# Hybrid conformer and pooling block on eight cores: 95 instead of 71 weight groups as bf16 halves, branch products ahead of low halves

## The chip, the cores and the metric

The kernel runs on the 8 cores of one Trainium2 chip. The metric is the time of the slowest core in device microseconds. The changed kernel is compared with the kernel before by the medians of their runs.

## What is computed

One layer of a decoder trunk in float32, for 1024 tokens of 1024 channels. A combined projection of the normed tokens gives five parts: value and gate of a convolution branch, the input of a pooling branch, and two gates. Both branches are merged by the gates, projected and added to the tokens. A gated feed-forward part with a short convolution follows.

```python
proj = jnp.einsum("bsd,dc->bsc", rmsnorm(x, norm_mix[l]), w_in[l]) + b_in[l]
ya = conformer_conv_branch(conv_val, conv_gate, ...)   # GLU, 31 taps, layer norm, silu, (1024, 1024)
yb = pool_branch(pool_in, pool_w[l], pool_scale[l])    # trailing means over 2, 4, 8, 16, four (256, 256)
merged = sigmoid(gate_a) * ya + sigmoid(gate_b) * yb
x = x + jnp.einsum("bsd,de->bse", merged, mix_w_out[l])
x = x + gdfn(rmsnorm(x, norm_ffn[l]), ...)             # up (1024, 5632), 3 taps, gelu(a) * g, down (2816, 1024)
return rmsnorm(x, norm_final)
```

## The kernel before

Each core computes 128 of the 1024 tokens, with 32 tokens of halo ahead of them, and reads all weights itself. The weights come in 124 groups of 512 KB (128 x 1024 f32), in the order in which they are used; a step `n` is a group. `GROUPS` gives the kinds: steps 0 to 15 are gate and value (`g`, `v`) of the convolution branch in turn, 16 to 23 are `b` (gate of the pool branch), 24 to 31 `p` (pool input), 32 to 38 `a` (gate of the convolution branch), 39 and 40 `w` (the four pool maps), 41 is the last `a`, 42 to 49 `o` (output of the convolution branch), 50 to 57 `x` (the mix), and from 58 (`FFN_FROM`) two up groups `u` and one down group `d` alternate, the down group three pairs behind (`DOWN_LAG`).

A group is multiplied in one of two ways. A group in `NATIVE` (and every `g`, `v`, `w`) goes to TensorE in f32 straight from the ring `raw`: 8 matmuls for an output tile, each two records in the trace. A group in `SPLIT` is cut in two bf16 halves first: ScalarE copies it to `w_hi` (`high_half`, L323), VectorE subtracts that copy from `raw` to give `w_lo` (`lows`, L497), and TensorE makes three bf16 matmuls in place of each one (L751 to L753, for down groups L761 to L763). The other operand is kept in halves as well: `h_hi` and `h_lo`, `z_hi` and `z_lo` (L377, L565), `pr_hi` and `pr_lo` for products of the feed-forward part (L469, L731). 71 groups are split before.

All engines run programs that are written step by step, and each works in the order of its program. So where a low half stands among VectorE's other work is set by a table: `HI_STEP` and `LO_STEP` give for each split group the step in which the halves are made, from the leads `HI_AHEAD` and `LO_AHEAD`, from the ring of 13 pairs of halves (`RING`), and in the feed-forward part from leads that shrink from 7 to 3. Within a step of the branch stage VectorE does, in this order: the pooled difference (L523), `lows(n)`, the gated value of a `v` step (L531), a reduction over the 31 taps (L541; that of value tile m in the second step after its group), at step 25 (`DIFF_AT`) the subtraction of the mean (L546), at step 29 (`INV_AT`) reciprocal and scaling of the layer norm (L491, L553), the products of the pool branch with their gate (`YB_AT`, L559), and the low halves of z (L565).

The taps of a value tile are multiplied by ScalarE (12, L408) and GpSimd (19 in one instruction, L686). The layer norm goes through five engines: TensorE takes the mean over channels (L740) ahead of the first `p` group, VectorE subtracts, ScalarE squares (L360), GpSimd adds up (L698, L699), TensorE takes the variance (L740) ahead of the sixth `p` group, ScalarE takes the root (L332), VectorE the reciprocal, and ScalarE the swish (L369).

The ring `raw` holds 18 groups. SyncE issues the load of group n when group n - 18 is free: for a split group when its low half is done, for a native one when its matmuls are done. Both waits stand in one queue. A PSUM bank is taken again when its old tile is evicted: by the products of L559 for the pool maps, and the first `o` group takes the bank of the last map.

Of the kernel before, what the change touches and what calls it, by code (L numbers as in the profile page):

```python
# [14 lines left out]
KT = DM // P  # L15
# [6 lines left out]
N = TAIL + OWN  # L22
# [7 lines left out]
FT = D_FF // P  # L30
# [30 lines left out]

NATIVE_DOWNS = [c for c in range(FT - 2) if c % 2 == 0 or c in (7, 13)]
NATIVE = [AT[kind, c] for kind in "bp" for c in range(KT)] + [AT["x", c] for c in range(KT // 2)] + [AT["a", 0], AT["a", 1], AT["u", 5]] + [AT["d", c] for c in NATIVE_DOWNS]
SPLIT = [n for n, (kind, c) in enumerate(GROUPS) if kind in "bpaoxud" and n not in NATIVE]
NTH_SPLIT = {n: i for i, n in enumerate(SPLIT)}
SPLIT_DOWNS = [c for c in range(FT) if AT["d", c] in NTH_SPLIT]
# [2 lines left out]
RAW = 18  # L71
RING = 13

HI_AHEAD, LO_AHEAD = 9, 7
FR = 4
PR = 2
PR_LAG = 2
# [37 lines left out]
HI_STEP, LO_STEP = {}, {}  # L115
_hi, _lo = -NGROUPS, -NGROUPS
for _i, _g in enumerate(SPLIT):
    _hi = max(_hi, _g - lead(_g, HI_AHEAD, 3), SPLIT[_i - RING] + 1 if _i >= RING else _hi)
    _lo = max(_lo, _g - lead(_g, LO_AHEAD, 3) + (_g > FFN_FROM + 6), _hi)
    HI_STEP[_g], LO_STEP[_g] = _hi, _lo  # L120


# [28 lines left out]
def build(nc, x, par_in, gain_in, stream, out):  # L151
# [9 lines left out]
    with ctx:  # L161
# [57 lines left out]
        def place(o, w, a=0):  # L219
            return bank(BANK_OF[o], a, w)  # L220
# [96 lines left out]
        def _(act):  # L317
# [37 lines left out]
            for n, (kind, c) in enumerate(GROUPS[:MIX_FROM]):  # L355
# [14 lines left out]
                if n + 1 in Z_AT:  # L370

                    k0, k1 = QUARTERS[Z_AT.index(n + 1)]
                    if k0 == 0:

                        act.wait_ge(group_done, AT["a", 1] + 1)
                    act.wait_ge(z_done, k1)
                    act.activation(z_hi[:, k0:k1, :], z[:, k0:k1, :], ACT.Copy).then_inc(z_hi_done, 1)  # L377
                if kind in "gpba":
# [109 lines left out]
        def _(vec):  # L488
# [27 lines left out]
            vec.tensor_tensor(glu[:, 0, :], place(("v", 0), T), rstd[:, 0:T], ALU.mult).then_inc(v0_scaled, 1)  # L516

            for n, (kind, c) in enumerate(GROUPS[:MIX_FROM]):
                if n in POOLED_AT:
                    g = POOLED_AT.index(n)  # L520
                    pair = slice(2 * g, 2 * g + 2)
                    vec.wait_ge(sums_done, g + 1)
                    vec.scalar_tensor_tensor(pooled[:, pair, :], pooled[:, pair, :], 1.0 / WINDOWS[g],  # L523
                                             pool_in[:, pair, PLEAD:PT], ALU.mult, ALU.subtract).then_inc(pooled_done, 1)
# [23 lines left out]
                if n == INV_AT:  # L548
# [2 lines left out]
                    vec.wait_ge(ln_inv, 1)  # L551
                    for k0, k1 in HALVES:
                        vec.tensor_tensor(acc[:, k0:k1, :], acc[:, k0:k1, :], over_tiles(rstd[:, 0:N], k1 - k0), ALU.mult).then_inc(ln_n, 1)  # L553
                if n in YB_AT:

                    for m in range(*HALVES[YB_AT.index(n)]):
                        vec.wait_ge(group_done, AT["w", m // (KT // 2)] + 1)
                        vec.wait_ge(sgb_done, m + 1)
                        vec.scalar_tensor_tensor(sgb[:, m, :], place(("w", m // 2), N, m % 2 * N), par1("scale", m),  # L559
                                                 sgb[:, m, :], ALU.mult, ALU.mult).then_inc(yb_done, 1)  # L560
                if n in Z_AT:

                    k0, k1 = QUARTERS[Z_AT.index(n)]
# [171 lines left out]
        def _(pe):  # L735
# [100 lines left out]
            for n in range(MIX_FROM, FFN_FROM):  # L836
                kind, c = GROUPS[n]
                weights_ready(n)
                if kind == "o":
                    output_tile(n, (kind, c), (z_hi, z_lo), 0, quarter_ready(z_lo_done) if c == 0 else None)  # L840
                    continue
                if n in NTH_SPLIT:
                    output_tile(n, (kind, c), (mg_hi, mg_lo), 0, (lambda k: (mg_lo_done, k + 1)) if c == KT // 2 else None)
                else:
                    output_tile(n, (kind, c), [mg], 0, (lambda k: (mg_done, k + 1)) if c == 0 else None)
                if c >= STAT_LAG:
                    x1_tile(c - STAT_LAG)
# [95 lines left out]
```

## Time and profile before

| | |
|---|---|
| median of the runs | 231.81 us (2 runs, 231.74 to 231.88) |
| the profiled execution | 230.65 us |
| its span, slowest core | 228.9 us (cores 226.8 to 228.9) |
| TensorE busy in the span | 215.6 us, 94% |
| VectorE busy | 186.3 us, 81% |
| ScalarE busy | 167.4 us, 73% |
| GpSimd busy | 101.9 us, 45% |
| weights read | 66.56 MB, 293 GB/s over the span |

Times in the trace are microseconds from the start of the span of the slowest core. Matmuls are pipelined, so the duration of one (220 ns) is longer than its distance to the next (some 57 ns), and rates are read from start to start. In the page, PE is TensorE, DVE is VectorE, ACT is ScalarE, POOL is GpSimd.

### The profile page before, as it was taken

How to read it: one execution, taken by the hardware profiler on the slowest of the kernel's cores; microseconds unless marked ns; L12 is line 12 of the kernel's file. 1: busy time of each engine (PE TensorE's matmuls, PEld its weight loads, DVE VectorE, ACT ScalarE, POOL GpSimd, SP SyncE). 2: the span in 40 equal slices, each digit the busy share in tenths (PEclk: the TensorE clock that was granted, in tenths of full speed). 3: DMA queues.
4: the chain of work that ended last, by engine and by line, in shares of the span. 5: the costliest groups of instructions: out<-in, count | busy, mean ns of one | idle time of the engine just before them, and what ended most of it. 6: DMA issues, size and time to landing. Idle time of an engine off the chain costs nothing.

```text
span 228.9 us, 5848 instructions; the slowest of 8 cores (226.8 to 228.9 us)
## 1 busy us (share of the span) xinstructions
PE 215.6 (94%) x2304; PEld 192.1 (84%) x2304; DVE 186.3 (81%) x267; ACT 167.4 (73%) x354; POOL 101.9 (45%) x81
## 2 busy tenths in 40 slices
PE   8999999999899999499999899999999999999990
PEld 8899999999899999499998797787787677767740
DVE  0289999998735969937898989999997997899972
ACT  5187989988179999228669698779677776786773
POOL 0018999999069920013454024632363233234320
PEclk9999999999999999889999999999999999999999
DMA  6999999999999999999999999999999999991002
GB/s 150 276 335 329 342 347 340 347 304 313 306 334 344 342 345 335 319 296 334 332 346 342 328 336 290 324 300 364 321 353 344 338 290 306 348 320 77 3 0 92
DMA packets 18746, 67.45 MB, mean 295 GB/s; under 512 B 2080, under 2 KB 2080, under 8 KB 18720
## 3 DMA queue, kind: packets, MB, share of 16 engines
q1 hardware_dynamic: 18720, 67.09, 89.4%
q8 instruction: 18, 0.29, 0.5%
q14 instruction: 8, 0.07, 0.2%
HBM read 66.56 MB, written 0.52 MB: 293 GB/s over the span
## 4 chain that ended last, share of the span: by engine, by line
PE 39%; DVE 32%; POOL 12%; issue 6%; ACT 5%; DMA 3%; SPq 0%; DVEq 0%; ACTq 0%; POOLq 0%
DVE w_lo L497 18%; POOL shared L686 12%; PE ps L748 12%; PE ps L751 7%; PE ps L752 6%; PE ps L753 6%; PE ps L765 5%; DVE shared L626 5%; DMA raw<-in_stream 3%; DVE acc L541 2%; DVE rstd L491 1%; ACT w_hi L323 1%; PE ps L740 1%; PE ps L761 1%; PE ps L763 1%
## 5 line engine op out<-in xcount | busy, mean ns | idle before, releaser
L497 DVE TENSOR_TENSOR w_lo<-raw,w_hi 128x1024 bf16<-128x1024 f32 x71 | 88.1, 1256 | 5.6 <-ACT w_hi L323 5.5
L323 ACT ACTIVATE w_hi<-raw 128x1024 bf16<-128x1024 f32 x71 | 74.2, 1047 | 1.9 <-DMA raw<-in_stream 1.9
L751 PE MATMUL ps<-h_lo,w_hi 128*128 128x130 bf16 x368 | 64.2, 220 | 2.0 <-DVE w_lo L497 1.2
L748 PE MATMUL ps<-xg,raw 128*128 128x160 f32 (+2 forms) x512 | 64.7, 289 | 0.0
L748 PEld LDWEIGHTS ps<-xg,raw 128*128 128x128 f32 x512 | 64.4, 190 | 0.0
L753 PE MATMUL ps<-h_hi,w_lo 128*128 128x130 bf16 x368 | 64.1, 219 | 0.0
L752 PE MATMUL ps<-h_hi,w_hi 128*128 128x130 bf16 x368 | 64.1, 219 | 0.0
L724 POOL TENSOR_TENSOR shared<-shared 128x128 f32<-128x128 f32 x22 | 26.5, 1203 | 57.7 <-DVE shared L626 29.8
L686 POOL TENSOR_TENSOR shared<-glu,par 128x2470 f32<-128x2470 f32 x8 | 38.1, 4823 | 16.7 <-DVE glu L531 16.7
L751 PEld LDWEIGHTS ps<-h_lo,w_hi 128*128 128x128 bf16 x368 | 35.8, 97 | 8.6 <-DVE w_lo L497 5.3
L752 PEld LDWEIGHTS ps<-h_hi,w_hi 128*128 128x128 bf16 x368 | 35.9, 98 | 3.8 <-issue 3.6
L541 DVE TENSOR_REDUCE acc<-shared 128x130 f32<-128x4030 f32 x8 | 34.8, 4349 | 1.6 <-POOL shared L686 1.6
L753 PEld LDWEIGHTS ps<-h_hi,w_lo 128*128 128x128 bf16 x368 | 35.6, 97 | 0.0
L408 ACT ACTIVATE shared<-glu,par 128x130 f32<-128x130 f32 x96 | 32.7, 514 | 3.4 <-DVE glu L531 3.1
L626 DVE SCALAR_TENSOR_TENSOR shared<-ps,par,shared 128x128 f32<-128x128 f32 x82 | 28.3, 348 | 6.2 <-ACT shared L454 4.8
L454 ACT ACTIVATE shared<-ps,par 128x128 f32<-128x128 f32 x41 | 18.4, 451 | 12.2 <-PE ps L753 12.2
L765 PE MATMUL ps<-raw,shared 128*128 128x512 f32 x48 | 23.2, 606 | 0.0
L751 PE MATMUL ps<-xg,w_hi 128*128 128x130 bf16 x88 | 16.6, 231 | 3.2 <-issue 3.2
L752 PE MATMUL ps<-xg,w_hi 128*128 128x130 bf16 x88 | 16.6, 231 | 0.0
L753 PE MATMUL ps<-xg,w_lo 128*128 128x130 bf16 x88 | 16.5, 230 | 0.0
L707 POOL TENSOR_TENSOR shared<-shared 128x130 bf16<-128x130 f32 x8 | 4.6, 576 | 24.2 <-ACT shared L423 24.2
L765 PEld LDWEIGHTS ps<-raw,shared 128*128 128x128 f32 x48 | 8.2, 190 | 5.7 <-issue 5.7
(114 smaller groups left out, 283.4 us busy)
## 6 DMA issues: line engine op xcount, KB each, us to landing
raw<-in_stream SPq DMA_DIRECT2D x124, 512.0 KB, 13.5
glu<-in_gain SPq DMA_DIRECT2D x1, 512.0 KB, 12.0
out<-sg SPq DMA_DIRECT2D x2, 256.0 KB, 2.3
head<-in_x SPq DMA_DIRECT2D x1, 352.0 KB, 3.5
par<-in_par SPq DMA_DIRECT2D x1, 328.0 KB, 10.4
head<-in_x SPq DMA_DIRECT2D x1, 320.0 KB, 5.7
```

Source lines behind the costliest of these rows:

```text
L323: act.activation(half_of(w_hi, n), raw_of(n), ACT.Copy).then_inc(hi_done, 1)
L408: act.activation(conv[m % CONV_BUFS][:, :, k], glu[:, m, k:k + N], ACT.Identity, bias=par1("conv_b", m) if k == 0 else 0.0, scale=par1("co ...
L497: vec.tensor_tensor(half_of(w_lo, m), raw_of(m), half_of(w_hi, m), ALU.subtract).then_inc(lo_done, 1)
L541: vec.tensor_reduce(acc[:, m, :], conv[m % CONV_BUFS], mybir.AxisListType.X, ALU.add).then_inc(added, 1)
L626: vec.scalar_tensor_tensor(up_conv[:, c % (2 * FR), :], u[:, k:k + OWN], par1("ffn_w", f * FTAPS + k), up_conv[:, c % (2 * FR), :], ALU.mu ...
L686: pool.tensor_tensor(conv[c % CONV_BUFS][:, :, ACT_TAPS:TAPS].rearrange("p n k -> p k n"), windows(glu[:, c, ACT_TAPS:ACT_TAPS + N], POOL_ ...
L724: pool.tensor_tensor(prod[:, p % FR, :], up_conv[:, (c - 1) % (2 * FR), :], up_conv[:, c % (2 * FR), :], ALU.mult).then_inc(prod_done, 1)
L748: return nc.tensor.matmul(dst, raw_of(n)[:, j * P:(j + 1) * P], x[0], start=start, stop=stop, skip_group_check=shared)
L751: nc.tensor.matmul(dst, hi, x_lo, start=start, stop=False, skip_group_check=shared)
L752: nc.tensor.matmul(dst, hi, x_hi, start=False, stop=False, skip_group_check=shared)
L753: return nc.tensor.matmul(dst, lo, x_hi, start=False, stop=stop, skip_group_check=shared)
L765: mm = nc.tensor.matmul(down_acc(h), x[0], half(raw_of(n), h), start=False, stop=c == FT - 1, skip_group_check=True)
```

## The change

It has four parts.

- `NATIVE` shrinks from 35 to 11 groups, so 95 groups are split instead of 71. Newly split are b4 to b7, all eight `p`, a0 and a1, x2 and x3, u5, and the down groups d0, d4, d7, d8, d12, d13 and d16.
- The leads of the halves grow by one step outside the feed-forward part. Halves of the new early groups are not made before the value steps are over: the table holds them back to step 16 (high) and 17 (low) and lets two groups through for each step.
- VectorE's products of the pool branch stand ahead of `lows(n)` in their step, in place of behind it.
- ScalarE's first high half of z writes over the normed input once b3 is done (before: a1), and the mix waits for low halves of its input from x2 on.

```diff
-NATIVE_DOWNS = [c for c in range(FT - 2) if c % 2 == 0 or c in (7, 13)]
-NATIVE = [AT[kind, c] for kind in "bp" for c in range(KT)] + [AT["x", c] for c in range(KT // 2)] + [AT["a", 0], AT["a", 1], AT["u", 5]] + [AT["d", c] for c in NATIVE_DOWNS]
+NATIVE_DOWNS = [c for c in range(FT) if c % 4 == 2]
+LAST_ON_XG = AT["b", KT // 2 - 1]
+NATIVE = [AT["b", c] for c in range(KT // 2)] + [AT["x", c] for c in range(2)] + [AT["d", c] for c in NATIVE_DOWNS]
...
-HI_AHEAD, LO_AHEAD = 9, 7
+HI_AHEAD, LO_AHEAD = 10, 8
...
-    _lo = max(_lo, _g - lead(_g, LO_AHEAD, 3) + (_g > FFN_FROM + 6), _hi)
+    _lo = max(_lo, _g - lead(_g, LO_AHEAD, 3) + (_g > FFN_FROM + 6), AT["v", KT - 1] + 2 + (_g - SPLIT[0]) // 2, _hi)
...
-                        act.wait_ge(group_done, AT["a", 1] + 1)
+                        act.wait_ge(group_done, LAST_ON_XG + 1)
...
             for n, (kind, c) in enumerate(GROUPS[:MIX_FROM]):
+                if n in YB_AT:
+
+                    for m in range(*HALVES[YB_AT.index(n)]):
+                        vec.wait_ge(group_done, AT["w", m // (KT // 2)] + 1)
+                        vec.wait_ge(sgb_done, m + 1)
+                        vec.scalar_tensor_tensor(sgb[:, m, :], place(("w", m // 2), N, m % 2 * N), par1("scale", m),
+                                                 sgb[:, m, :], ALU.mult, ALU.mult).then_inc(yb_done, 1)
...
-                    output_tile(n, (kind, c), (mg_hi, mg_lo), 0, (lambda k: (mg_lo_done, k + 1)) if c == KT // 2 else None)
+                    output_tile(n, (kind, c), (mg_hi, mg_lo), 0, (lambda k: (mg_lo_done, k + 1)) if c == 2 else None)
```

The seven lines that make the products stood behind the scaling of the layer norm before. `_hi` has the same kind of term as `_lo`, with 1 in place of 2. Lines of VectorE, GpSimd and TensorE move by one in the changed kernel or by seven to eight between the two places of the moved products.

VectorE around its last two reductions, before. `acc<-shared` from 4030 elements is a reduction (its row here gives the output), `acc<-acc,ps` subtracts the mean, `rstd<-std` is the reciprocal of the layer norm:

```order
L531 SCALAR_TENSOR_TENSOR glu<-ps,head,sig 128x160
L541 TENSOR_REDUCE acc<-shared 128x130 x2
L546 TENSOR_TENSOR acc<-acc,ps 128x520 x2
L497 TENSOR_TENSOR w_lo<-raw,w_hi 128x1024 x3
L491 RECIPROCAL rstd<-std 128x130
L553 TENSOR_TENSOR acc<-acc,rstd 128x520 x2
L523 SCALAR_TENSOR_TENSOR pooled<-pooled,pool_in 128x260
```

VectorE at the same place, now:

```order
L539 SCALAR_TENSOR_TENSOR glu<-ps,head,sig 128x160
L549 TENSOR_REDUCE acc<-shared 128x130
L498 TENSOR_TENSOR w_lo<-raw,w_hi 128x1024 x2
L549 TENSOR_REDUCE acc<-shared 128x130
L498 TENSOR_TENSOR w_lo<-raw,w_hi 128x1024 x12
L554 TENSOR_TENSOR acc<-acc,ps 128x520 x2
L498 TENSOR_TENSOR w_lo<-raw,w_hi 128x1024 x4
L492 RECIPROCAL rstd<-std 128x130
```

Two low halves stand between the last two reductions, twelve between the last reduction and the subtraction of the mean, and four instead of three ahead of the reciprocal.

VectorE at the end of the branch stage, before. `xg<-shared,xg` is a low half of z, `sg<-ps,par,sg` four products of the pool branch:

```order
L565 TENSOR_TENSOR xg<-shared,xg 128x260
L497 TENSOR_TENSOR w_lo<-raw,w_hi 128x1024 x4
L559 SCALAR_TENSOR_TENSOR sg<-ps,par,sg 128x130 x4
L497 TENSOR_TENSOR w_lo<-raw,w_hi 128x1024
L559 SCALAR_TENSOR_TENSOR sg<-ps,par,sg 128x130 x4
```

VectorE at the same place, now:

```order
L566 TENSOR_TENSOR xg<-shared,xg 128x260
L498 TENSOR_TENSOR w_lo<-raw,w_hi 128x1024 x3
L525 SCALAR_TENSOR_TENSOR sg<-ps,par,sg 128x130 x4
L498 TENSOR_TENSOR w_lo<-raw,w_hi 128x1024
L525 SCALAR_TENSOR_TENSOR sg<-ps,par,sg 128x130 x4
L498 TENSOR_TENSOR w_lo<-raw,w_hi 128x1024
```

One low half fewer stands ahead of the products.

ScalarE from the last taps to the root of the variance, before. `shared<-acc` is the squares, `sg<-ps,head` an eviction of a b group, `pool_in<-ps,head` one of a pool group:

```order
L408 ACTIVATE shared<-glu,par 128x130 x6
L395 ACTIVATE sg<-ps,head 128x130 x7
L393 ACTIVATE pool_in<-ps,head 128x146
L360 ACTIVATE shared<-acc 128x520 x2
L323 ACTIVATE w_hi<-raw 128x1024
L393 ACTIVATE pool_in<-ps,head 128x146
```

ScalarE from the squares on, now; it ends with the root:

```order
L361 ACTIVATE shared<-acc 128x520 x2
L324 ACTIVATE w_hi<-raw 128x1024
L394 ACTIVATE pool_in<-ps,head 128x146
L324 ACTIVATE w_hi<-raw 128x1024
L394 ACTIVATE pool_in<-ps,head 128x146
L324 ACTIVATE w_hi<-raw 128x1024
L394 ACTIVATE pool_in<-ps,head 128x146
L324 ACTIVATE w_hi<-raw 128x1024
L394 ACTIVATE pool_in<-ps,head 128x146
L333 ACT_TABLE_LOAD
L333 ACTIVATE std<-ps,eps 128x130
```

The pairs of high half and eviction between squares and root are four, as before; ahead of the squares there are 15 high halves now and none before.

## Rows read from the trace of the kernel before

**Rows 1.** The page, parts 1, 4 and 5: engines, chain, low halves of weights.

```profile
PE 215.6 (94%) x2304; PEld 192.1 (84%) x2304; DVE 186.3 (81%) x267; ACT 167.4 (73%) x354; POOL 101.9 (45%) x81
...
PE 39%; DVE 32%; POOL 12%; issue 6%; ACT 5%; DMA 3%; SPq 0%; DVEq 0%; ACTq 0%; POOLq 0%
...
L497 DVE TENSOR_TENSOR w_lo<-raw,w_hi 128x1024 bf16<-128x1024 f32 x71 | 88.1, 1256 | 5.6 <-ACT w_hi L323 5.5
```

**Rows 2.** Stages: length, busy PE, PEld, DVE, ACT, POOL; clock, DMA share, GB/s.

```profile
60.80:96.90 36.10, 32.85 (x352) 32.68 (x351) 26.76 (x36) 27.97 (x48) 15.74 (x20) 0.98 1.01 335
95.80:99.20 3.40, 3.40 (x33) 3.40 (x34) 1.69 (x4) 0.00 (x0) 0.00 (x0) 0.50 0.98 281
...
110.30:131.00 20.70, 19.61 (x256) 18.55 (x254) 19.21 (x43) 15.69 (x32) 7.65 (x6) 1.00 1.01 339
131.00:217.00 86.00, 84.53 (x1033) 66.17 (x1033) 79.16 (x133) 66.22 (x119) 32.25 (x30) 1.00 0.88 289
```

**Rows 3.** TensorE's timeline: start, length, instructions, wait ahead in brackets.

```profile
60.64 10.10 PE L748 MATMUL ps<-xg,raw 128*128 128x146 f32 x80
...
80.56 0.22 PE L751 MATMUL ps<-h_lo,w_hi 128*128 128x130 bf16 x1
...
87.36 3.80 PE L748 MATMUL ps<-pooled,raw 128*128 128x130 f32 x32
...
95.76 0.27 PE L751 MATMUL ps<-xg,w_hi 128*128 128x130 bf16 x1 [3.25 <-issue]
...
217.69 1.93 PE L765 MATMUL ps<-raw,shared 128*128 128x512 f32 x4
219.46 0.38 PE L761 MATMUL ps<-w_hi,pr_lo 128*128 128x512 bf16 x1
...
220.75 0.38 PE L761 MATMUL ps<-w_hi,pr_lo 128*128 128x512 bf16 x1
```

**Rows 4.** VectorE's timeline, from the start to the o groups.

```profile
15.91 5.97 DVE L536 TENSOR_TENSOR h_lo<-xg,h_hi 128x640 bf16<-128x640 f32 x2
...
50.95 4.35 DVE L541 TENSOR_REDUCE acc<-shared 128x130 f32<-128x4030 f32 x1
...
60.84 1.30 DVE L546 TENSOR_TENSOR acc<-acc,ps 128x520 f32<-128x520 f32 x2 [0.58 <-PE ps L740]
...
87.82 4.62 DVE L497 TENSOR_TENSOR w_lo<-raw,w_hi 128x1024 bf16<-128x1024 f32 x4
...
94.54 1.12 DVE L559 SCALAR_TENSOR_TENSOR sg<-ps,par,sg 128x130 f32<-128x130 f32 x4
...
105.74 0.29 DVE L590 TENSOR_TENSOR shared<-ps,sg 128x130 f32<-128x130 f32 x1 [0.74 <-PE ps L753]
...
107.42 0.28 DVE L590 TENSOR_TENSOR shared<-ps,sg 128x130 f32<-128x130 f32 x1
```

**Rows 5.** ScalarE's timeline: the last six taps, the root of the variance.

```profile
53.11 1.99 ACT L408 ACTIVATE shared<-glu,par 128x130 f32<-128x130 f32 x6
...
71.49 1.28 ACT L332 ACT_TABLE_LOAD   x1
72.79 0.37 ACT L332 ACTIVATE std<-ps,eps 128x130 f32<-128x130 f32 x1
```

**Rows 6.** GpSimd's timeline: products of the first and last value tile, sums.

```profile
16.16 5.15 POOL L686 TENSOR_TENSOR shared<-glu,par 128x2470 f32<-128x2470 f32 x1 [15.19 <-DVE glu L531]
...
51.03 4.78 POOL L686 TENSOR_TENSOR shared<-glu,par 128x2470 f32<-128x2470 f32 x1 [0.17 <-DVE glu L531]
...
65.71 0.74 POOL L699 TENSOR_TENSOR shared<-shared 128x260 f32<-128x260 f32 x1
```

**Rows 7.** VectorE's timeline among the up groups; below, its waits from 131 to 217 us.

```profile
165.10 1.21 DVE L497 TENSOR_TENSOR w_lo<-raw,w_hi 128x1024 bf16<-128x1024 f32 x1
...
210.09 2.61 DVE L497 TENSOR_TENSOR w_lo<-raw,w_hi 128x1024 bf16<-128x1024 f32 x2
...
DVE shared L626 <- ACT shared L454: 5.3, 10, 1.3
```

More of the change, by code:

```diff
@@ L117 @@
 for _i, _g in enumerate(SPLIT):
-    _hi = max(_hi, _g - lead(_g, HI_AHEAD, 3), SPLIT[_i - RING] + 1 if _i >= RING else _hi)
-    _lo = max(_lo, _g - lead(_g, LO_AHEAD, 3) + (_g > FFN_FROM + 6), _hi)
+    _hi = max(_hi, _g - lead(_g, HI_AHEAD, 3), AT["v", KT - 1] + 1 + (_g - SPLIT[0]) // 2, SPLIT[_i - RING] + 1 if _i >= RING else _hi)
+    _lo = max(_lo, _g - lead(_g, LO_AHEAD, 3) + (_g > FFN_FROM + 6), AT["v", KT - 1] + 2 + (_g - SPLIT[0]) // 2, _hi)
     HI_STEP[_g], LO_STEP[_g] = _hi, _lo
@@ L553, in _ @@
                         vec.tensor_tensor(acc[:, k0:k1, :], acc[:, k0:k1, :], over_tiles(rstd[:, 0:N], k1 - k0), ALU.mult).then_inc(ln_n, 1)
[L554 to L560, printed above, removed]
                 if n in Z_AT:
```

## The prediction

> **What bounds the kernel now.** I began with the page. TensorE is busy for 94% of the span and VectorE for 81% [rows 1]. But TensorE holds only 39% of the chain that ended last, VectorE 32% and GpSimd 12% [rows 1], so no single engine is the bound all the time. So I cut the span into stages [rows 2]. From 60.8 to 96.9 us VectorE is busy 26.8 of 36.1 us. From 131 to 217 us, the up and down groups, TensorE is busy 84.5 and VectorE 79.2 of 86 us: both are nearly full.
>
> TensorE's timeline [rows 3] shows the first five pool groups in one piece from 60.64 us; the matmul of the variance follows at its end, at 70.7 us, without a wait. Before the first o group TensorE waits 3.25 us. The timeline of VectorE [rows 4] names the last wait: the products of the pool branch (L559) stand behind four low halves and end at 95.66 us, where o0 starts at 95.76. It also shows that the subtraction of the mean (L546) follows the last reduction at once. Each later step of the layer norm hangs on that subtraction: squares on ScalarE, sums on GpSimd, the variance on TensorE, root and swish on ScalarE, halves of z.
>
> **What is removed on TensorE.** 24 groups go from f32 to bf16 halves. A pool group in f32 is 16 records: 80 records in 10.10 us are 2.02 us a group; with 130 columns 32 records in 3.80 us are 1.90. Five bf16 groups run from 80.56 to 87.36 us, 1.36 us each. A native down group is 1.77 us (217.69 to 219.46), a split one 1.29 (219.46 to 220.75) [rows 3]. That is 24 times about 0.5, some 12 us less for TensorE.
>
> **What is added elsewhere.** 24 low halves on VectorE at 1.15 us, the pace of the four in a row that take 4.62 us [rows 4], are 27.6 us; 24 high halves on ScalarE at 0.95 to 1.05 are about 24 us; seven more pairs of pr_hi and pr_lo are 2 us on ScalarE and 5 us on GpSimd. VectorE idles 42.6 us of the 228.9 us span (186.3 busy) [rows 1]. The question is where its new work lies.
>
> **Branch stage, step by step.** The order puts two low halves ahead of the last reduction, and twelve behind it, ahead of the subtraction of the mean. The twelve belong to b6, b7, all pool groups, a0 and a1. VectorE works in order, so all wait for them, although most are needed late.
> - The sixth reduction ends at 55.3 us [rows 4]. Two low halves take it to 57.6. ScalarE has two high halves more ahead of its last six taps (53.1 us in [rows 5]), so these end near 57.0 and are covered. The last reduction ends at 62.0 instead of 60.3.
> - Twelve low halves at 1.15 are 13.8 us. ScalarE makes the high halves of a pair and one eviction in 2.3 us and stays ahead. The subtraction starts at 75.9 us instead of 60.84: 15.0 us later.
> - From its start to the end of GpSimd's sums it took 5.6 us (66.45 less 60.84) [rows 4, 6]. They end at 81.5. TensorE came to the variance at 70.7 [rows 3], so the sums had 4.3 us of slack, which are gone: 10.8 us later. Meanwhile TensorE stands still: before b4, which it reaches near 51.6 us (four b groups of 1.84 us earlier than it ended all eight) and whose low half ends at 56.4 (4.8 us); before b6, whose low half is the first of the twelve (4 us); and before the variance (7 us).
> - ScalarE has four high halves and four evictions between squares and root; they used to fall into time in which it waited for data. Now they are on the path: 4 x 1.32 = 5.3 us from 78.7 to 84.0, then the table (1.28) and the root (0.37), which ends at 85.7 instead of 73.16 [rows 5]: 12.5 us later.
> - Swish, high and low halves of z then follow in the old order, at the old pace; I allow 0.6 us for a low half of weights between two of z. The last low half of z ends at 100.9 instead of 87.8, where the run of four low halves begins [rows 4]. Behind it three low halves instead of four stand ahead of the branch products, then four products, a low half and four products: 3.45 + 1.12 + 1.15 + 1.12 = 6.8. So o0 starts at 107.7 instead of 95.76. **Term 1: +12.0 us.** The part of the change that moves the products is thus worth about 1 us.
>
> The nearest rows bound this. If high halves cost ScalarE nothing, the term is 10 us. If a low half costs 1.26, as in the mean of its group [rows 1], it is 14.
>
> TensorE's clock: the granted clock was 0.50 from 95.8 to 99.2 us, just after the 3.25 us wait [rows 2, 3], the lower of the two levels. The wait before o0 is as long as before, so I charge nothing there. After the three new waits TensorE waits for others anyway. If one such stretch counts, it costs 1.7 us.
>
> One rule speaks against the 1.7 us at the reduction. Two low halves of h with 640 columns each took 5.97 us, while GpSimd's product ran from 16.16 to 21.31 us [rows 4, 6]; one of weights with 1024 columns takes 1.21 [rows 7]. The Trainium skill, "SBUF — State Buffer", section "Who interferes with whom", says that a VectorE instruction with two SBUF inputs contends with a GpSimd instruction that reads SBUF, and that the later one is blocked until the first ends. By that rule the first low half waits for the product that ends at 55.81 us, 0.5 us, and the total is 249.5 instead of 249.
>
> **o and x groups.** With a low half VectorE needs 1.68 us for an o group (105.74 to 107.42) [rows 4], TensorE 1.36. Five o groups in a row have a low half now, before it was two. Three more at 0.32 us make the last mg, for which x0 waits, 1.0 us later. In the x groups VectorE has eight low halves before and after and is busy 19.2 of 20.7 us [rows 2], so what TensorE saves on x2, x3 and u5 buys nothing. **Term 2: +1.0 us**, between 0 and 2.5.
>
> **Up and down groups.** Seven low halves more (d0, d4, d7, d8, d12, d13, d16). One that stands alone takes 1.21 us; one that stands next to another adds 1.40 (two take 2.61) [rows 7]. Two stand alone and five next to another: 9.4 us. VectorE waited 5.3 us in this stage for ScalarE's first tap [rows 7], which ran late because TensorE did. TensorE is now faster by 3.5 us and VectorE the slower, so these waits vanish, and 9.4 less 5.3 stay. **Term 3: +4.1 us**, between 1 (part of TensorE's gain counts) and 9.4 (no wait is used up). The halves of the products are made two steps behind the pair, and their group comes three pairs later: hidden.
>
> DMA stays covered. It is busy 0.88 to 1.01 of each stage up to 217 us [rows 2], and TensorE's timeline shows no wait for it in the stages after 60 us. Buffers come free later with a later TensorE, but the weights are then needed later by as much. Cost 0; if the queue runs dry while w0 and w1 wait, 2 us.
>
> **Sum.** 12.0 + 1.0 + 4.1 = 17.1 us on the profiled execution's 230.65 us (span 228.9, the rest lies around it) are 247.8. The median of the runs is 231.81, 1.16 us above it. Forecast 248.9, say 249 us.
>
> **Rivals.**
> - TensorE is the bound and VectorE's idle 42.6 us take in the 27.6 us. For it: 94% against 81% [rows 1], and 42.6 is more than 27.6. Against: VectorE is in order, and of the 42.6 us only 9.3 lie between 60.8 and 96.9 us and 6.8 between 131 and 217 [rows 2]. It gives 231.8 less 12: 220 us, faster. Chance 0.04.
> - The layer norm has more slack than I read, the branch stage costs nothing and gives TensorE back 7 us up to there, and only terms 2 and 3 are paid: 231.8 + 5.1 less 7 = 230 us. For it: 4.3 us of slack at the variance are real. Against: the delay is 15. Chance 0.05.
> - The waits pile up: low clock after each of three long waits (5 us), none of the 5.3 us in the last stage used up, and a dry queue (2 us): 249 + 12 = 261 us. For it: [rows 2, 3] show the low clock after one wait. Against: VectorE, not TensorE, sets the pace then. Chance 0.08.
> - My forecast: 0.83.
>
> **How the numbers follow.** The low ends are 10 + 0 + 1, with 231.8: 243; high ends 14 + 2.5 + 9.4: 258. Leaving out a part on either side gives 241 to 257, since the rivals hold 0.09 below and 0.08 above. The likeliest case and the pile-up are both slower by over 2%: 0.91; the second rival is within 2%: 0.05; the first is faster by over 2%: 0.04. About 2% is what a measurement of this kernel can tell from no change.
>
> **What would show it.** In the profile after: the last reduction starts at 57.6 us, twelve low halves without a hole behind it, L554 (the subtraction) at 76; TensorE with waits of 4 to 8 us before b4, b6 and the variance; o0 at 108; no idle of VectorE for ScalarE's taps between 144 us and the end. It is wrong if the subtraction starts before 70 us, if the o groups start before 100 us, or if TensorE has no wait above 1 us for a low half before 80 us. Term 3 is wrong if VectorE still idles over 2 us in the up and down groups.

## The result, and the profile after

The changed kernel takes 254.42 us in the median of 11 runs (253.72 to 258.42), the kernel before 231.55 us in the median of 10 (230.59 to 231.96). The ratio is 1.0995, with a 95% interval of 1.0972 to 1.1018: the change costs 22.9 us. The forecast was 249.0 us, which is 17.2 us more than the median it started from, with a range of 241 to 257. Direction and range held, and the forecast was 5.4 us too low.

In the sets of experiments that are marked below, TensorE was granted less of its clock than in these runs, on one die or on both, so a result is compared with the kernel before only in the same set and where the cores compared had like clocks.

The profiled execution took 254.46 us, its span 252.6 us on core 3 (before: 228.9 us). The page after, parts 1, 4 and 5, against [rows 1]:

```profile
PE 216.1 (86%) x2454; PEld 189.5 (75%) x2454; DVE 216.7 (86%) x291; ACT 191.6 (76%) x385; POOL 113.0 (45%) x88
...
DVE 48%; POOL 15%; PE 14%; issue 12%; ACT 6%; DMA 3%; SPq 0%; ACTq 0%; DVEq 0%; POOLq 0%
...
L498 DVE TENSOR_TENSOR w_lo<-raw,w_hi 128x1024 bf16<-128x1024 f32 x95 | 119.8, 1285 | 1.9 <-ACT w_hi L324 1.9
```

The chain has turned round: VectorE holds 48% of it instead of 32%, TensorE 14% instead of 39%. VectorE is busy for 30.4 us more, TensorE for about as long as before, although 24 groups cost it less. It works part of that time at the lower clock, as the stages show (length, busy PE, PEld, DVE, ACT, POOL; clock, DMA share, GB/s), to be read against [rows 2]:

```profile
56.80:61.30 4.50, 4.50 (x42) 4.50 (x43) 4.50 (x2) 4.50 (x9) 2.14 (x2) 0.50 1.03 330
...
62.60:110.00 47.40, 38.06 (x507) 37.45 (x508) 42.28 (x51) 36.08 (x61) 16.96 (x20) 0.88 0.90 293
...
106.70:113.50 6.80, 6.80 (x71) 6.80 (x72) 2.37 (x6) 2.00 (x4) 0.79 (x2) 0.57 1.02 274
...
145.00:240.00 95.00, 83.59 (x1042) 63.14 (x1038) 87.81 (x136) 73.78 (x131) 38.26 (x36) 1.00 0.75 249
```

VectorE's timeline after, against [rows 4]: the last two reductions, the run of twelve, the subtraction (L554), the reciprocal, the branch products (L525), a wait for TensorE in the o groups, the first eviction of an x group (L581), a wait for a high half in the x groups, then first tap and last low halves of the up and down groups:

```profile
55.27 3.16 DVE L498 TENSOR_TENSOR w_lo<-raw,w_hi 128x1024 bf16<-128x1024 f32 x2
58.35 4.34 DVE L549 TENSOR_REDUCE acc<-shared 128x130 f32<-128x4030 f32 x1
62.61 13.70 DVE L498 TENSOR_TENSOR w_lo<-raw,w_hi 128x1024 bf16<-128x1024 f32 x12
76.23 1.28 DVE L554 TENSOR_TENSOR acc<-acc,ps 128x520 f32<-128x520 f32 x2
...
84.77 0.97 DVE L492 RECIPROCAL rstd<-std 128x130 f32<-128x130 f32 x1 [1.03 <-ACT std L333]
...
99.90 3.49 DVE L498 TENSOR_TENSOR w_lo<-raw,w_hi 128x1024 bf16<-128x1024 f32 x3
...
105.48 1.12 DVE L525 SCALAR_TENSOR_TENSOR sg<-ps,par,sg 128x130 f32<-128x130 f32 x4
...
112.10 0.29 DVE L591 TENSOR_TENSOR shared<-ps,sg 128x130 f32<-128x130 f32 x1 [1.91 <-PE ps L754]
...
123.31 0.29 DVE L581 TENSOR_TENSOR shared<-ps,head 128x130 f32<-128x130 f32 x1 [0.58 <-PE ps L749]
...
136.02 1.23 DVE L498 TENSOR_TENSOR w_lo<-raw,w_hi 128x1024 bf16<-128x1024 f32 x1 [0.77 <-ACT w_hi L324]
...
145.69 0.74 DVE L627 SCALAR_TENSOR_TENSOR shared<-acc,par,shared 128x128 f32<-128x128 f32 x2 [0.57 <-ACT shared L455]
...
242.88 2.61 DVE L498 TENSOR_TENSOR w_lo<-raw,w_hi 128x1024 bf16<-128x1024 f32 x2
```

TensorE's timeline after, against [rows 3]: the starts of b4, b6, the variance and o0, each with its wait:

```profile
56.80 0.29 PE L752 MATMUL ps<-h_lo,w_hi 128*128 128x130 bf16 x1 [4.88 <-DVE w_lo L498]
...
63.87 0.23 PE L752 MATMUL ps<-h_lo,w_hi 128*128 128x130 bf16 x1 [2.01 <-DVE w_lo L498]
...
81.53 0.95 PE L741 MATMUL ps<-shared,mean_w 128*128 128x130 f32 x4 [4.59 <-POOL shared L700]
...
106.70 0.27 PE L752 MATMUL ps<-xg,w_hi 128*128 128x130 bf16 x1 [3.34 <-issue]
```

ScalarE's timeline after, from the squares to the root, against [rows 5]; one pair of high half and eviction stands for four:

```profile
76.94 1.24 ACT L361 ACTIVATE shared<-acc 128x520 f32<-128x520 f32 x2 [5.59 <-DVE acc L554]
78.09 1.04 ACT L324 ACTIVATE w_hi<-raw 128x1024 bf16<-128x1024 f32 x1
79.04 0.36 ACT L394 ACTIVATE pool_in<-ps,head 128x146 f32<-128x146 f32 x1
...
83.07 1.28 ACT L333 ACT_TABLE_LOAD   x1
84.37 0.37 ACT L333 ACTIVATE std<-ps,eps 128x130 f32<-128x130 f32 x1
```

GpSimd's timeline after, against [rows 6]: the last product, two sums for the mean, the last sum of squares:

```profile
51.10 4.68 POOL L687 TENSOR_TENSOR shared<-glu,par 128x2470 f32<-128x2470 f32 x1 [0.20 <-DVE glu L539]
55.63 1.71 POOL L693 TENSOR_TENSOR window_sums<-acc 128x260 f32<-128x260 f32 x1
57.42 1.60 POOL L695 TENSOR_TENSOR window_sums<-window_sums,acc 128x260 f32<-128x260 f32 x1
...
79.88 1.60 POOL L700 TENSOR_TENSOR shared<-shared 128x260 f32<-128x260 f32 x1
```

The difference of the spans, 23.7 us, falls into three parts that can be read off these rows.

- Up to o0: 106.70 instead of 95.76, **+10.9 us**.
- o and x groups, from o0 to the first tap: 145.69 less 106.70 is 39.0; before it was 132.03 less 95.76, 36.3: **+2.7 us**.
- Up and down groups, from the first tap to the end of the last low half: 245.4 less 145.7 is 99.7; before 89.6 (132.0 to 221.6): **+10.1 us**. The tail behind it took 7.2 us and 7.3.

These are the slowest cores of the two profiles. By the medians of all eight cores the three parts are 10.9, 1.5 and 10.5 us, together 22.9. The second part is larger on core 3 than on any other core of the changed kernel (39.0 us from o0 to the first tap, where the others have 37.7 to 37.8).

The waits from 145 to 240 us name who is late in the third part (us in total, times, longest), against the last row of [rows 7]:

```profile
ACT pr_hi L470 <- PE ps L764: 5.6, 3, 2.3
DVE shared L627 <- ACT shared L455: 5.6, 8, 1.9
```

VectorE still waits 5.6 us for ScalarE's first tap. It was to have no such wait left. One row of them is new in kind: ScalarE's high half of a product (pr_hi) waits for TensorE, for matmuls of a down group.

### The profile page after: what moved, and what is told of

Same layout as the page of the kernel before. It is cut to its first block, busy times and chain, and to the rows that moved or that the text cites. A ratio compares the mean times of both kernels' runs of the same rounds, so it can differ in the third digit from the quotient of the medians.

```text
span 252.6 us, 6241 instructions; the slowest of 8 cores (250.7 to 252.6 us)
## 1 busy us (share of the span) xinstructions
PE 216.1 (86%) x2454; PEld 189.5 (75%) x2454; DVE 216.7 (86%) x291; ACT 191.6 (76%) x385; POOL 113.0 (45%) x88
## 4 chain that ended last, share of the span: by engine, by line
DVE 48%; POOL 15%; PE 14%; issue 12%; ACT 6%; DMA 3%; SPq 0%; ACTq 0%; DVEq 0%; POOLq 0%
DVE w_lo L498 30%; POOL shared L687 8%; DVE shared L627 8%; DVE acc L549 4%; DMA raw<-in_stream 3%; PE ps L752 2%; POOL window_sums L669 2%; PE ps L754 2%; PE ps L753 2%; PE ps L766 2%; POOL shared L725 2%; ACT w_hi L324 1%; PE ps L749 1%; POOL pooled L672 1%; ACT shared L455 1%
## 5 line engine op out<-in xcount | busy, mean ns | idle before, releaser
L498 DVE TENSOR_TENSOR w_lo<-raw,w_hi 128x1024 bf16<-128x1024 f32 x95 | 119.8, 1285 | 1.9 <-ACT w_hi L324 1.9
L752 PE MATMUL ps<-h_lo,w_hi 128*128 128x130 bf16 (+1 forms) x488 | 91.2, 228 | 17.5 <-DVE w_lo L498 16.8
L324 ACT ACTIVATE w_hi<-raw 128x1024 bf16<-128x1024 f32 x95 | 98.9, 1048 | 0.0
L753 PE MATMUL ps<-h_hi,w_hi 128*128 128x130 bf16 (+1 forms) x488 | 90.9, 227 | 0.0
L754 PE MATMUL ps<-h_hi,w_lo 128*128 128x130 bf16 (+1 forms) x488 | 90.8, 227 | 0.0
L753 PEld LDWEIGHTS ps<-h_hi,w_hi 128*128 128x128 bf16 x488 | 49.4, 101 | 1.4 <-issue 1.3
L754 PEld LDWEIGHTS ps<-h_hi,w_lo 128*128 128x128 bf16 x488 | 49.1, 101 | 0.0
L749 PE MATMUL ps<-xg,raw 128*128 128x160 f32 (+1 forms) x288 | 37.7, 294 | 0.0
L749 PEld LDWEIGHTS ps<-xg,raw 128*128 128x128 f32 x288 | 37.7, 190 | 0.0
L732 POOL TENSOR_TENSOR pr_lo<-shared,pr_hi 128x128 bf16<-128x128 f32 x17 | 15.3, 898 | 15.5 <-ACT pr_hi L470 15.5
```

What stands on the lines that cost most here:

```text
L324: act.activation(half_of(w_hi, n), raw_of(n), ACT.Copy).then_inc(hi_done, 1)
L498: vec.tensor_tensor(half_of(w_lo, m), raw_of(m), half_of(w_hi, m), ALU.subtract).then_inc(lo_done, 1)
L749: return nc.tensor.matmul(dst, raw_of(n)[:, j * P:(j + 1) * P], x[0], start=start, stop=stop, skip_group_check=shared)
L752: nc.tensor.matmul(dst, hi, x_lo, start=start, stop=False, skip_group_check=shared)
L753: nc.tensor.matmul(dst, hi, x_hi, start=False, stop=False, skip_group_check=shared)
L754: return nc.tensor.matmul(dst, lo, x_hi, start=False, stop=stop, skip_group_check=shared)
```

## The experiments

I began from this theory. Two things cost the 23 us: in the branch stage VectorE's extra low halves ahead of the layer norm, and in the up and down groups the ring of two pairs pr_hi and pr_lo (`PR = 2`). The pair for a down group may only be written when the split down group two before it is done. Before, native and split down groups nearly alternated. Now three split ones follow each other (3 to 5, 7 to 9, and so on), so ScalarE stands in its queue with pr_hi and the next tap behind it. The rival for the second part: VectorE is simply full, and the ring changes nothing.

### The up and down groups alone, with rings of two and three

In the first set TensorE got 0.88 to 0.94 of its clock in all kernels, and the kernel before took 248.39 us. The first kernel is the kernel before with only the changed down groups, and with `AT["u", 5]` taken out of `NATIVE`:

```diff
-NATIVE_DOWNS = [c for c in range(FT - 2) if c % 2 == 0 or c in (7, 13)]
+NATIVE_DOWNS = [c for c in range(FT) if c % 4 == 2]
```

> The kernel before with only the eight groups u5, d0, d4, d7, d8, d12, d13, d16 split in addition. The trace after shows +10.1 us from the first tap to the last low half, where the prediction had +4.1 us. Theory A (ScalarE's pr_hi waits for a buffer of its ring of two wherever three down groups in a row are split, and the first tap stands behind it): about +10 us over the kernel before, near 241.5 us, with VectorE still idle about 5 us for the first tap. Theory B (the prediction's term: only VectorE's added work less its old waits): +4 to +5 us, near 236 us. Theory C (the longer stage after comes from the late start and the DMA queue): +4 us here as well, with no wait over 1 us.

The second is the same with one more edit:

```diff
-PR = 2
+PR = 3
```

> As e1_ffn_only, with a ring of three for pr_hi and pr_lo instead of two. Theory A: the two long waits of VectorE (1.9 us each) and part of the short ones go, 3 to 5 us faster than e1_ffn_only, near 237 us. Theories B and C: the same time as e1_ffn_only within 0.5 us.

With two: 255.37 us (254.96 to 255.53). With three: 250.42 us (249.76 to 250.77), 4.95 us less. Beside the kernel before this is 7.0 and 2.0 us more. The 10 us that theory A named were meant for full clock, where this part was not run alone. Waits of the first kernel on core 4 from 143 to 240 us, then first tap and last low halves on VectorE:

```profile
DVE shared L626 <- ACT shared L454: 6.0, 9, 1.9
ACT pr_hi L469 <- PE ps L763: 5.6, 3, 2.3
```

```profile
144.37 0.74 DVE L626 SCALAR_TENSOR_TENSOR shared<-acc,par,shared 128x128 f32<-128x128 f32 x2 [0.57 <-ACT shared L454]
...
241.95 2.61 DVE L497 TENSOR_TENSOR w_lo<-raw,w_hi 128x1024 bf16<-128x1024 f32 x2
```

The same two views of the second kernel, on the same core; its waits hold no row of pr_hi for TensorE at all:

```profile
DVE shared L626 <- ACT shared L454: 2.1, 7, 0.6
```

```profile
143.70 0.74 DVE L626 SCALAR_TENSOR_TENSOR shared<-acc,par,shared 128x128 f32<-128x128 f32 x2 [0.57 <-ACT shared L454]
...
236.72 2.61 DVE L497 TENSOR_TENSOR w_lo<-raw,w_hi 128x1024 bf16<-128x1024 f32 x2
```

From the first tap to the end of the last low half it is 100.1 us with two and 95.6 with three (the pair's 2.53 to the start of what follows included). So the ring is worth 4.6 us of the stage, and a 1.9 us wait for a tap becomes 0.6. The rest above the 89.6 us of before is some 6 us. That is about what VectorE's seven added low halves cost it once the waits that go are taken off. The theory of the ring holds. The first kernel has the stage as long as the changed kernel has it although its branch stage is that of before, so theory C, the late start, falls.

### The whole change with a ring of three

Only `PR = 3` differs from the changed kernel. It ran in three sets.

> The changed kernel with a ring of three for pr_hi and pr_lo. Theory A: 3 to 5 us faster than the changed kernel, near 250.5 us. Theories B and C: 254.4 us as it was.

> The same kernel as e4_after_ring3; its first call ran on a chip whose TensorE was granted 0.89 to 0.93 of its clock in every kernel, before (248.4 us) included. Where before takes its usual 231.6 us: Theory A (ScalarE blocked by the ring of two): 250 to 251 us against 254.4 for the changed kernel, ratio to before 1.08. Theories B and C: ratio 1.10 as for the changed kernel.

> The changed kernel with a ring of three for pr_hi and pr_lo, on a chip where before takes 231.6 to 232.2 us. On the two chips with the lower clock the ring of three took 4.95 us from the kernel with only the down groups changed. Theory A (ScalarE stands at pr_hi for the group three down groups back, and VectorE's first tap behind it): from the first tap to the last low half 95 to 96 us instead of 100.2, total 249.5 to 250.5 us, ratio to before 1.08. Theory B (VectorE's load alone): 254.4 us, ratio 1.10.

It took 249.64 us (248.54 to 250.83) in the first set, 249.28 (248.90 to 249.34) in the second and 250.05 (249.60 to 251.99) in the fourth. In the profile of the fourth set the cores of one die had 0.95 to 0.96 of the clock, about as in the changed kernel's own profile. There the spans are 247.2 to 247.6 us, beside 250.7 to 252.6 in that profile: about 4 us less. On core 0 the stage is 95.5 us (144.17 to 237.18, and 2.53). The taps' row among the waits of that core:

```profile
DVE shared L627 <- ACT shared L455: 2.1, 7, 0.6
```

The medians of the same kernel in the three sets, with clocks of 0.86 to 0.97, stay within 0.8 us, which fits VectorE setting its pace.

### The branch stage alone

The changed kernel with the down groups as before, and with `AT["u", 5]` put back into `NATIVE`:

```diff
-NATIVE_DOWNS = [c for c in range(FT) if c % 4 == 2]
+NATIVE_DOWNS = [c for c in range(FT - 2) if c % 2 == 0 or c in (7, 13)]
```

> The changed kernel with u5 and the down groups as before: only the b, p, a and x groups, the leads and the order of the branch products are changed. If the stages add up, this costs what the trace after shows up to the first tap: 13.7 us less about 1.1 us for u5, so +12 to +13.5 us over before, near 244.5 us, and with e1_ffn_only it adds to the 22.9 us of the whole change within 1.5 us. Rival (the stages overlap: a late branch stage lets halves of weights run ahead, so the sum of both parts is larger than the whole): e1 and e3 together over 25 us.

> The same kernel as e3_branch_only, whose first call ran on the chip with the lower clock (there it was as fast as before, 247.2 against 248.4 us). Where before takes 231.6 us: +12 to +13.5 us if the late subtraction and VectorE's load are the cause, near 244.5 us. Less than +6 us if the first call tells the rule and not the effect of a slower TensorE.

> Third call of the branch part alone; the first two ran on chips that granted TensorE about 0.9 of its clock, where before took 248.4 and 253.2 us and this kernel 247.2 and 250.7. Where before takes 231.6 us: +12 to +13.5 us, near 244.5 us.

In the first set it took 247.20 us (245.84 to 247.30) beside 248.39 for the kernel before: no loss there, where TensorE's clock is low. In the second it took 250.71 us (249.69 to 250.74). In the third set, with the clock near full, it took 241.80 us (241.72 to 242.30) beside 232.21: ratio 1.0405 (1.0364 to 1.0446), 9.6 us. I had expected 12 to 13.5. VectorE's timeline there, core 4:

```profile
75.86 1.28 DVE L554 TENSOR_TENSOR acc<-acc,ps 128x520 f32<-128x520 f32 x2
...
142.25 0.74 DVE L627 SCALAR_TENSOR_TENSOR shared<-acc,par,shared 128x128 f32<-128x128 f32 x2 [0.57 <-ACT shared L455]
...
229.28 2.61 DVE L498 TENSOR_TENSOR w_lo<-raw,w_hi 128x1024 bf16<-128x1024 f32 x2
```

The branch stage is as late as in the whole change (o0 at 106.43 us on this core, 106.10 on the same core of the changed kernel), and the last stage is as long as before: 89.6 us. So the 22.9 us split into 9.6 us for the branch part and, as what is left, 13 us for seven down groups and u5. Of these 13, about 4 to 5 are the ring and about 6 are VectorE's seven low halves. u5 is 2.0: from the first eviction of an x group to the reciprocal of the second norm it is 14.9 us here and 16.9 in the changed kernel, on every core (before: 16.3). The 0.8 us that are left lie within what the 9.6 us are uncertain by (8.5 to 10.4).

### Is it the place of the low halves, or their number?

The second set (clock 0.86 to 0.94) asked whether the order alone costs the 15 us at the subtraction. Both kernels of this section keep the ring of two. The changed kernel itself was not run in this set. Its twin with a ring of three took 249.28 us, so with the 4.6 to 4.95 us of the ring it would have taken about 254 us, an estimate. This kernel is the changed one with the steps of the layer norm moved ahead of the low halves:

```diff
-MEAN_BEFORE = AT["p", 0]
-DIFF_AT = AT["p", 1]
-SQUARE_AT = AT["p", 1]
+MEAN_BEFORE = AT["b", 4]
+DIFF_AT = AT["b", 2]
+SQUARE_AT = AT["b", 4]
```

> The changed kernel with the mean ahead of b4 on TensorE, its subtraction behind two low halves instead of twelve on VectorE and the squares ahead of two pairs of high halves; variance, root, reciprocal stay in their steps. Theory D (the order alone: the late subtraction is carried on to the end of the branch stage): the subtraction starts near 65 us instead of 76.2 and the o groups start up to 10 us earlier, near 97 us, total about 244 us. Theory E (VectorE's load: the low halves that no longer stand ahead of the subtraction stand ahead of the reciprocal, and VectorE is busy 42 of 47 us in this stage anyway): the reciprocal starts near 82 instead of 84.8 us, total 251.5 to 253 us.

It took 255.84 us (255.29 to 256.18), some 2 us more than that estimate. VectorE's timeline, core 4:

```profile
65.28 1.29 DVE L554 TENSOR_TENSOR acc<-acc,ps 128x520 f32<-128x520 f32 x2
66.50 19.66 DVE L498 TENSOR_TENSOR w_lo<-raw,w_hi 128x1024 bf16<-128x1024 f32 x14
86.08 0.95 DVE L492 RECIPROCAL rstd<-std 128x130 f32<-128x130 f32 x1
```

The subtraction is 11 us earlier than in the changed kernel, and the reciprocal is not earlier at all (86.08 us, beside 85.05 in the changed kernel with a ring of three on the same chip). So moving the subtraction alone gives nothing: theory D falls. The low halves only change places and stand between subtraction and reciprocal. Here they take 1.40 us each, where the twelve took 1.14. Theory E, VectorE's load, is the nearer one. It expected a small gain, with the reciprocal at 82 us and 251.5 to 253 us in all, and there was none. It had counted the low halves at the old pace.

Then the number: the changed kernel with the pool groups, a0 and a1 in f32 again, so ten low halves fewer:

```diff
-LAST_ON_XG = AT["b", KT // 2 - 1]
-NATIVE = [AT["b", c] for c in range(KT // 2)] + [AT["x", c] for c in range(2)] + [AT["d", c] for c in NATIVE_DOWNS]
+LAST_ON_XG = AT["a", 1]
+NATIVE = [AT["b", c] for c in range(KT // 2)] + [AT["p", c] for c in range(KT)] + [AT["a", 0], AT["a", 1]] + [AT["x", c] for c in range(2)] + [AT["d", c] for c in NATIVE_DOWNS]
```

> The changed kernel with the eight pool groups, a0 and a1 in f32 again: ten low halves less on VectorE (11.5 us), TensorE 5.5 us more. Both theories D and E say that most of the branch stage's 11 us go: two low halves ahead of the last reduction and two behind it remain. The o groups start at 97.5 to 99 us instead of 106.7, total 245.5 to 247 us. If instead the leads or the moved branch products cost the time, it stays above 250 us.

It took 253.03 us (252.72 to 253.75), where 245.5 to 247 were expected. VectorE's timeline, core 4:

```profile
67.04 1.30 DVE L554 TENSOR_TENSOR acc<-acc,ps 128x520 f32<-128x520 f32 x2 [2.80 <-PE ps L741]
...
79.75 0.97 DVE L492 RECIPROCAL rstd<-std 128x130 f32<-128x130 f32 x1 [3.97 <-ACT std L333]
```

With ten low halves fewer the subtraction comes 9.5 us earlier than in the kernel with a ring of three (76.51 us), and the reciprocal 5.3 us earlier. But now VectorE waits 2.80 and 3.97 us, for TensorE and what hangs on it, and o0 starts only 3.7 us earlier (103.38 beside 107.08; by the medians of the eight cores 2.6 us earlier). TensorE at 0.9 of its clock is now among what VectorE waits for. So the number of low halves does move the layer norm, and o0 with it, but by less than expected. The time missed the expectation by 6 us, and it is only about 1 us below the estimate for the changed kernel. The expectation also said that above 250 us the leads or the moved products would be the cause. The time can't tell that here, since the kernel before took 253.22 us in this set as well. The products alone are a gain, as the next run shows; the longer leads were never run alone. What ten low halves fewer save at full clock was not run and stays open.

### The products ahead of the low halves, alone

The third set, near full clock: the kernel before with only the seven lines of the branch products moved ahead of `lows(n)`.

> The kernel before with only one part of the change: VectorE's products of the pool branch ahead of the low halves of their step. One low half less stands ahead of the products, on which the first o group waits 3.25 us. The prediction priced this part at 1.15 us: the o groups start at 94.6 instead of 95.76 us. Theory F (the gain is carried on): 230.4 us where before takes 231.6. Theory G (the next low half, now behind the products, is late for its group and gives it back, or VectorE's full x and up stages absorb it): 231.6 us, the same. On a chip that grants TensorE less than its full clock: the same as before within 0.5 us.

It took 230.56 us beside 232.21: ratio 0.9917 (0.9883 to 0.9951), so 1.9 us less by the ratio, where theory F said 1.15. TensorE's timeline, core 4:

```profile
94.43 0.22 PE L751 MATMUL ps<-xg,w_hi 128*128 128x130 bf16 x1 [2.11 <-issue]
```

On this core o0 starts at 94.43 instead of 95.76 us [rows 3], and 1.3 us are kept to the next norm: its reciprocal starts at 125.27 instead of 126.59. The other cores show a second thing. The stretch around o0 on core 4, then on core 2:

```profile
94.00:101.00 7.00, 6.57 (x88) 6.60 (x89) 4.52 (x11) 0.63 (x3) 0.86 (x2) 0.76 0.99 315
```

```profile
94.00:101.00 7.00, 6.56 (x116) 6.59 (x117) 5.06 (x13) 2.15 (x6) 1.30 (x3) 1.00 0.98 323
```

TensorE is busy for as long on both, but core 2 keeps the upper clock and gets more done. So do six of the eight cores here, and only core 0 in the kernel before. Where the clock stays up it takes 34.7 us from o0 to the first tap, where it falls 36.3. By the medians of the eight cores o0 is 0.6 us earlier and this stretch 1.6 us shorter. So part of the gain is a clock that did not fall, and no run separates the two. The length of the wait alone does not decide it: the clock fell after 2.11 us on core 4 and stayed up after 3.15 us on core 6. This part of the change is a gain, under 1%, and the only one that a run shows by itself. The kernel is the fastest of the study, by a little.

One more try in the fourth set: the same kernel with 14 matmuls of the mean weights, which feed nothing, ahead of o0, so that TensorE has no idle time there.

```diff
+                if n == MIX_FROM:
+                    keep_warm(14, STAT_BANK)
```

> The kernel before with the branch products ahead of the low halves and, ahead of the first o group, 14 matmuls of the mean weights with themselves into a free PSUM bank (results unused), which fill TensorE's wait of 3.2 us. Theory H (the granted clock falls to 0.50 because of that wait, and the first o groups then run at half rate): the clock stays 1.0, the eight o groups take 11 instead of 12.5 us, and 1.0 to 1.7 us come off e7_yb_first's 230.6: 229 to 229.6 us. Theory I (VectorE's x and up stages take the gain back): 230.6 us.

It took 251.66 us (251.37 to 253.06). This time is set by the four to six cores that had 0.87 to 0.88 of the clock, and it says nothing of theory H. In the executions in which all of cores 0 to 3 kept their clock, their median spans were 226.2 to 227.6 us, where the kernel before had 227.5 to 228.9 in the same set and the dies of the kernel without these matmuls 226.0 to 228.4 in the third. The clock stays up on these four cores, as the stretch around o0 shows on core 1:

```profile
91.00:106.00 15.00, 15.00 (x232) 14.97 (x231) 10.97 (x26) 8.01 (x15) 2.43 (x6) 1.00 0.99 308
```

But the matmuls themselves take 3.34 us, more than the 2 to 3 us of the wait that they fill, and o0 starts later on three of the four cores (median 95.8 us beside 94.8). Theory H named 229 to 229.6 us, which no execution here can show. Whether a shorter row of them would gain is open.

## Why the forecast was right in direction and too low

**Up to o0: 12.0 us forecast, 10.9 measured.** The steps hold one by one. The last reduction starts at 58.35 us (forecast 57.6), the twelve low halves follow without a hole and take 13.70 (13.8), the subtraction is at 76.23 (75.9), GpSimd's sums end at 81.5 (81.5), and ScalarE's four pairs stand on the path, 4.96 us (5.3). The root ends at 84.74 (85.7), and from the last low half of z to o0 it is 6.8 us as forecast. So the term was 1.1 us too large, mostly at the squares ahead of the four pairs: the first pair starts 1.9 us behind the start of the subtraction, where I had 2.8. The wait before the variance was 4.6 us instead of 7, and that before b6 2.0 instead of 4, because TensorE ran at half clock in between (0.50 from 56.8 to 61.3 us and again from 64.8 to 68.2) and came later. These waits are not on the path.

The first step was 0.75 us late, and the rule had pointed that way. Two low halves took 3.16 us (1.76 and 1.48) where two of the twelve take 2.28. They began beside GpSimd's product (until 55.78 us), and GpSimd's two sums took 1.71 and 1.60 us beside them (0.77 and 0.73 before). The Trainium skill, "SBUF — State Buffer", section "Who interferes with whom", has a VectorE instruction with two SBUF inputs and a GpSimd instruction that reads SBUF block each other, whichever comes later. That put the reduction at 58.1 us, nearer to the trace than my 57.6. No run here took the sums away, so the trace agrees with the rule but does not single it out.

**o and x groups: 1.0 forecast, 2.7 measured on the slowest core, 1.5 by the medians.** The term was mis-sized, and three pieces make it up. From o0 to the first eviction of an x group it is 16.61 us instead of 14.55. VectorE's row before was:

```profile
110.31 0.29 DVE L580 TENSOR_TENSOR shared<-ps,head 128x130 f32<-128x130 f32 x1 [0.61 <-PE ps L748]
```

The three further low halves among the o groups are 0.9 us of these 2.1 (1.0 forecast): five evictions of o groups follow each other at 1.67 us, where three of these distances were 1.36. The other 1.2 us are the clock, and "I charge nothing there", said of the clock before o0, is the step that failed. On this core the granted clock was at the lower of its two levels, 1.2 GHz, for most of the 6.8 us from o0 on (0.57 on average), where it had been there for 3.4 us before. VectorE waits 1.68, 1.91 and 1.05 us for TensorE in the first o groups (1.68, 1.05 and 0.74 before). Cores 1, 2 and 5, whose clock came back sooner, take 15.45 us there and show the 0.9 us alone. The third piece is 0.6 us in the x groups, on every core. u5's halves stand there now, and ScalarE's table load comes late ahead of its high half, so VectorE waits 0.77 us at 136.02 us. The term had no price for that.

**Up and down groups: 4.1 forecast, 10.1 measured.** This is the step that failed. It said of pr_hi and pr_lo that "their group comes three pairs later: hidden", and of VectorE's 5.3 us of waits for taps that "these waits vanish". By the prediction's own sign, over 2 us of idle, the term is wrong: VectorE waited 5.6 us. I had counted how far ahead the pair is made and not how long it is held: the ring has two places, and the pair for one split down group takes the place of the second split one before it. With the natives gone from between, that one is still ahead on TensorE. The profile shows it where the longest wait of a tap is, first TensorE, then ScalarE, then VectorE:

```profile
205.30 0.38 PE L764 MATMUL ps<-w_lo,pr_hi 128*128 128x512 bf16 x1
```

```profile
205.77 0.31 ACT L470 ACTIVATE pr_hi<-shared 128x128 bf16<-128x128 f32 x1 [2.25 <-PE ps L764]
205.99 1.04 ACT L324 ACTIVATE w_hi<-raw 128x1024 bf16<-128x1024 f32 x1
206.94 0.44 ACT L455 ACTIVATE shared<-ps,par 128x128 f32<-128x128 f32 x1
```

```profile
207.41 0.74 DVE L627 SCALAR_TENSOR_TENSOR shared<-ps,par,shared 128x128 f32<-128x128 f32 x2 [1.94 <-ACT shared L455]
```

A down group's last matmul releases pr_hi, a high half stands between it and the tap, and VectorE has been idle for 1.94 us when the tap is there. A ring of three takes 4.6 us out of the stage. What then remains, 5.9 us, is the term that I meant to size at 4.1: seven low halves at 9.4 us less 3.2 us of waits that do go (5.3 to 2.1), within 0.3. So VectorE's load alone would have missed by 1.8 us, since 2.1 us of waits stayed that I had let vanish, and the other 4.2 us of the miss (4.6 by the medians) are one queue behind one ring. The 10.1 us lie above the term's own high end of 9.4, and the 2.7 us above the 2.5 of the term before it. That the total still fell within 241 to 257 us is in part luck: the first term, 1.1 us too large, and the room of a range that adds up three high ends made up for it.

**DMA: 0 forecast, 0 measured.** The DMA share of the last stage fell from 0.88 to 0.75 [rows 2], and no engine waited for weights after the start.

**The rivals.** TensorE as the bound (220 us) fell: its work shrank and it waited for VectorE. Slack in the layer norm (230 us) fell: TensorE waited 4.6 us for the variance. The pile-up (261 us) was partly real. The low clock did follow the waits before b4 and b6, but VectorE set the pace there, and only the one at o0 cost, 1.2 us on the slowest core. Of its 5.3 us of unused waits in the last stage I had the number and not the cause.

## What to carry to other kernels

An engine that works in order adds its extra work to whatever stands behind it, so busy time is weighed at the place where it is put in, not over the span. When a change makes more steps of one kind follow each other, count the places of every ring that such a step takes, not only how early it is filled: here one more pair of buffers was worth 4.6 us, and it needed no new work. Test the parts of a combined change alone, since the gain in this one, the products ahead of the low halves, was hidden under some 25 us of loss.

## What was unexpected of the hardware

A low half of 128 x 1024 took 1.14 us in the run of twelve, 1.40 us in the run of fourteen, with GpSimd at its sums for part of the time, and 1.58 us (two in 3.16) beside GpSimd's product and sums. So a low half beside GpSimd's work took up to 40% longer here; no run kept the place and took GpSimd's work away, so the cause is argued from the overlap, not shown.

The same kernel got different TensorE clocks in different sets of runs. The kernel before had median times of 231.6 to 232.2 us where the mean clock was 0.98 to 1.00, and 248.4, 249.2 and 253.2 us in three sets that granted less on one die or both (0.81 to 0.92 on the cores concerned). The second and the third set name the same chip number, with 253.2 us in one and 232.2 in the other. The changed kernel with a ring of three took 249.3 to 250.1 us in all three. The change moves work from TensorE to VectorE, and what it costs depends on what TensorE is granted: the branch part cost 9.6 us near full clock and nothing in the first set (247.2 us beside 248.4).
